# A memory projection moved into the expert stage, deferred weight loads, and two norms joined in one stage, in an fp32 network on one core

### What is the reference?

```python
x = x + g2 * moe_ffn(h2, ...)              # end of the hybrid layer (g2: 1024 factors, made from c)
x = rms(x, final_g)                        # first_block's last norm
# second_block
h = h + _even_mixer(_rms(h, ev_norm), ...) # ev_w_in: 1024 x 1984
h = h + _cross(_rms(h, xa_norm[0]), _rms(mem, xa_mem_norm[0]), xa_wq[0], xa_wkv[0], xa_wo[0])

def _cross(h, mem_n, wq, wkv, wo):
    q = _heads(h @ wq, XA_HEADS)
    k, v = jnp.split(mem_n @ wkv, 2, axis=-1)   # wkv: 1024 x 2048
    ...
```

### What was edited?

1. **Deferred loads.** `weight_loads` no longer issues, within a stage, the loads into the slots of that stage's last items: of the last one where a stage has more than one item, of the last four of `mod1` and `mod2`, of the last three of `moe`. The next stage's SP list begins with them.
2. **Memory side of cross-attention 0.** The norm of the memory is woven into the expert stage: the memory is loaded at step 3, its squares summed at 16 and 17, the root taken at 18 and 20, the factors spread by one product at 23, and the transposes made four at a time at steps 31, 39, 47 and 55. The eight K/V units become plain fp32 units (`memory_unit`): six at the end of the expert stage's PE list, after the last `down`, one in the even layer's norm stage, one in `mlan`. ACT copies their results. Stage `mem_norm0` and stage `xa_kv0` are gone. In the ring the six K/V items stand ahead of `ev_w_in`, the seventh too, the eighth behind it.
3. **g2 earlier.** DVE multiplies each block's output by g2 as it copies it out of PSUM, in two operations of 64 partitions instead of one copy of 128; the shared part is multiplied and added to x at steps 14 and 15; the fetched rows are added to x directly. The four last DVE operations are gone.
4. **One norm for two.** `norm_twice` replaces the final norm, the constants' stage and `ev_norm`: DVE multiplies x by `final_g`, both sums of squares are taken, and the second root is worked out from them (of y's sum, with the first's epsilon carried along). The constants' loads are issued by ACT in the same stage, behind the roots. PE runs the seventh K/V unit behind the transposes and the spread product.
5. Buffers are allocated and closed at other places, so that all of this fits.

```diff
@@ weight_loads @@
+        own = [n for n, item in enumerate(self.w.items) if item[0] == name]
+        late = set(own[-self.LATE.get(name, 1):]) if len(own) > 1 else set()
+
+        def free(n):
+            return n < RING or (self.w.items[n - RING][0] in done and n - RING not in late)
...
-            while w.issued < len(w.items) and (w.issued < RING or w.items[w.issued - RING][0] in done):
+            while w.issued < len(w.items) and free(w.issued):
...
+    LATE = {"mod1": 4, "mod2": 4, "moe": 3}
@@ plan_weights @@
+        for j in range(6):
+            early_kv("moe", j)
+        early_kv("ev_norm", 6)
         ev = d["ev_w_in_2"][0]
         wide("ev_in", "ev_in", ev, False, 0, 1984)
+        early_kv("mlan", 7)
@@ norm_twice, PE and DVE @@
+                    mm.then_inc(turned, 1)
+                    pe.wait_ge(diag_made, 2)
+                    nc.tensor.matmul(ps[:, 4, 0:S], ones, diag[:].rearrange("p t q -> p (t q)"), start=True,
+                                     stop=True).then_inc(spread, 1)
+                    self.memory_unit(pe, 6, 7)
...
+                    dve.wait_ge(landed, 16)
+                    for t in range(TT):
+                        v.tensor_tensor(y[:, t, :], x[:, t, :], g[:], ALU.mult).then_inc(gained, 1)
+                    dve.wait_ge(gained, TT)
+                    ch.step(v.tensor_tensor_reduce(out=sq2[:], in0=y[:, 1, :], in1=y[:, 1, :], scale=1.0, scalar=0.0,
@@ moe, PE @@
+                        elif i in TURN:
+                            pe.wait_ge(xg_made, DC * (i // GRP + 2))
+                            for j in range(2):
+                                for t in range(TT):
...
+                    pe.wait_ge(mem_made, 5)
+                    for j in range(6):
+                        self.memory_unit(pe, j, KV_BANKS[j])
@@ moe, ACT @@
+                        if i == 3:
+                            act.wait_ge(xl_made, TT)
+                            act.dma_start(h2[:], d["mem_2"][0].rearrange("(t p) n -> p t n", p=P)).then_inc(mem_landed, 16)
@@ moe, DVE @@
-                            v.tensor_copy(ob[:, s % 3, :], ps[:, 5 + s % 2, :]).then_inc(ob_made, 1)
+                            for half in range(2):
+                                at_half = slice(half * CAP, (half + 1) * CAP)
+                                scaled = v.tensor_tensor(ob[at_half, s % 3, :], ps[at_half, 5 + s % 2, :],
+                                                       self.g2[at_half, half * 512:(half + 1) * 512], ALU.mult)
+                            scaled.then_inc(ob_made, 1)
...
-                    for t in range(TT):
-                        ch.step(v.tensor_tensor(acc[:, t, :], acc[:, t, :], g2, ALU.mult))
-                        ch.step(v.tensor_tensor(self.x[:, t, :], self.x[:, t, :], acc[:, t, :], ALU.add))
+    def memory_unit(self, pe, j, bank):
+        w.arrived(pe, key)
+        for i in range(2):
+            for k in range(DC):
...
+                mm = nc.tensor.matmul(ps[:, bank, i * S:(i + 1) * S], a, b, start=(k == 0), stop=(k == DC - 1))
+        mm.then_inc(w.filled, 1)
@@ cross @@
-            self.norm_features(f"mem_norm{i}", self.mem, memT, d["xa_mem_norm_2"][i])
+            if i == 1:
+                self.norm_features("mem_norm1", self.mem, memT, d["xa_mem_norm_2"][1])
@@ run @@
-        self.norm("final_g", self.x, None, d["final_g"], tokens=self.x)
```

More of the change, by code:

```diff
@@ L145, in __exit__, with close @@
         return self.ctx.__exit__(*exc)
+    def close(self):
+        for sem in self.sems:
+            self.nc.gpsimd.sem_clear(sem)
+        self.sems = []
+        self.ctx.close()
     def sbuf(self, name, shape, dtype=F32):
@@ L224, in __init__ @@
         self.ctx = ExitStack()
[L225 removed]
+        self.layer, self.scan, self.mixing, self.shifts = ExitStack(), ExitStack(), ExitStack(), ExitStack()
         self.psum = self.ctx.enter_context(nc.psum_tensor("psum", [P, 8, 512], F32))
@@ L612, in column, with count_unit @@
         return self.col[p0:p1, at:at + 1]
+    def count_unit(self, j):
+        w = self.w
+        w.n_filled += 1
+        w.done_at[w.index[(("xa_wkv", 0), j)]] = w.n_filled
+        return w.n_filled
     def norm(self, name, x, dst, gain_dram, modulate=None, out_dram=None, tokens=None, normed=None):
@@ L1281, in rwkv_chunks @@
         self.scan.close()
-        self.mod = self.keep("modulation_2", [P, 4 * D], self.layer, "right")
+        self.g2 = self.keep("gate_2", [P, D], self.layer, "right")
+        self.mod = self.keep("modulation_2", [P, 3 * D], self.shifts, "right")
         with Stage(nc, "rwgn") as s2:
@@ L1973, in _ @@
                             v.tensor_scalar(row[:], rowf[:], -(CAP + 1.0), None, ALU.add).then_inc(row_made, 1)
+                        elif i in (14, 15):
+                            t = i - 14
+                            dve.wait_ge(acc_made, 4)
+                            ch.step(v.tensor_tensor(acc[:, t, :], acc[:, t, :], self.g2[:], ALU.mult))
+                            ch.step(v.tensor_tensor(self.x[:, t, :], self.x[:, t, :], acc[:, t, :], ALU.add))
+                        elif i in (16, 17):
+                            t = i - 16
+                            dve.wait_ge(mem_landed, 32)
+                            ch.step(v.tensor_tensor_reduce(out=acc[:, 0, :], in0=h2[:, t, :], in1=h2[:, t, :], scale=1.0, scalar=0.0,
+                                                           op0=ALU.mult, op1=ALU.add, accum_out=mstat[:, t:t + 1]))
+                            if t == 1:
+                                v.tensor_scalar(mstat[:, 0:2], mstat[:, 0:2], 1.0 / D, 1e-6, ALU.mult, ALU.add).then_inc(mem_summed, 1)
+                                dve.wait_ge(mem_summed, 1)
+                        elif i == 20:
+                            self.inverse_root(dve, ch, mem_rooted, 1, mstat[:, 0:2], mstat[:, 2:4], mstat[:, 4:6])
+                            for t in range(TT):
+                                v.tensor_scalar(mdiag[:, t, :], self.ident[:], mstat[:, 2 + t:3 + t], None,
+                                                ALU.mult).then_inc(mem_diag, 1)
+                        elif i == SPREAD:
+                            dve.wait_ge(mem_spread, 1)
+                            v.tensor_copy(mfactor, ps[:, 3, 0:S]).then_inc(mem_made, 1)
+                            dve.wait_ge(mem_made, 1)
+                        elif i in TURN:
+                            b = TURN.index(i)
+                            dve.wait_ge(mem_turned, b + 1)
+                            for j in range(2):
+                                scaled = v.scalar_tensor_tensor(out=self.memT[:, 2 * b + j, :], in0=ps[:, 3, j * S:(j + 1) * S],
+                                                              scalar=mgain[:, 2 * b + j:2 * b + j + 1], in1=mfactor,
+                                                              op0=ALU.mult, op1=ALU.mult)
+                            scaled.then_inc(mem_made, 1)
                     for n in range(16):
@@ L2089, in even_mixer @@
                 kr, krt = st.sbuf("kr", [P, TT, DH]), st.sbuf("kr_tmp", [P, TT, DH])
-                summed, rooted, steps, ready, turned = (st.sem(x) for x in (
-                    "summed", "rooted", "steps", "ready", "turned"))
+                summed, rooted, steps, ready, turned, unit_made = (st.sem(x) for x in (
+                    "summed", "rooted", "steps", "ready", "turned", "memory_kv_made"))
+                unit_at = self.count_unit(7)
                 with nc.Block() as block:
```

187 lines of the change are left out of this document (151 added, 36 removed).

### Where does the old version spend its time?

How to read it: one execution, slowest core, us unless ns; L and a number is a source line. 1 busy time by engine, 2 the same in 40 slices (tenths; PEclk the granted TensorE clock), 3 DMA queues, 4 the chain that set the end, 5 groups by cost and what they waited for, 6 DMA issues and landing times. The chain is left out here.

```text
span 2349.7 us, 33684 instructions
## 1 busy us (share of the span) xinstructions
PE 1988.3 (85%) x13945; PEld 1557.1 (66%) x13945; DVE 916.1 (39%) x1274; ACT 653.0 (28%) x911; POOL 19.9 (1%) x20
## 2 busy tenths in 40 slices
PE   5869789879989999999963757888998967888997
PEld 3739577666555555555522746878977946878976
DVE  2644464452211111111126454444445445444444
ACT  1311211222111111111101223333543364333543
POOL 0000000000000000000011000000000000000000
PEclk8877889779999999999986868999999989989999
DMA  9370144135999888889974312424554512423551
GB/s 336 135 261 3 54 148 140 40 117 205 420 419 352 352 348 347 347 347 359 358 267 148 117 36 72 144 72 144 180 179 144 180 37 72 144 73 118 187 179 46
DMA packets 203243, 448.00 MB, mean 191 GB/s; under 512 B 13426, under 2 KB 138272, under 8 KB 182612
## 3 DMA queue, kind: packets, MB, share of 16 engines
q1 hardware_dynamic: 177712, 403.14, 46.8%
q10 hardware_dynamic: 23076, 34.33, 4.1%
q0 software_dynamic: 2304, 8.39, 0.9%
HBM read 507.93 MB, written 25.97 MB: 227 GB/s over the span
## 5 line engine op out<-in xcount | busy, mean ns | idle before, releaser
L1755 PE MATMUL psum<-weight_ring,moe_block_tokens_T 128*64 128x256 f32 x1520 | 343.9, 379 | 12.8 <-issue 12.4
L1756 PE MATMUL psum<-weight_ring,moe_block_tokens_T 128*64 128x256 f32 x1520 | 344.3, 380 | 0.0
L1755 PEld LDWEIGHTS psum<-weight_ring,moe_block_tokens_T 128*64 128x64 f32 x1520 | 207.1, 137 | 159.9 <-issue 68.8
L1756 PEld LDWEIGHTS psum<-weight_ring,moe_block_tokens_T 128*64 128x64 f32 x1520 | 207.2, 137 | 0.0
L1775 PE MATMUL psum<-weight_ring,moe_hidden 128*64 128x512 f32 x760 | 183.9, 605 | 0.0
L1814 ACT ACTIVATE moe_gate_up<-psum 128x256 f32<-128x256 f32 x95 | 36.4, 383 | 466.3 <-PE psum L1756 466.3
L1954 DVE TENSOR_TENSOR moe_hidden<-psum,moe_silu 128x128 f32<-128x128 f32 x95 | 27.7, 292 | 314.3 <-ACT moe_silu L1820 314.3
L1960 DVE COPY moe_block_out<-psum 128x512 f32<-128x512 f32 x95 | 65.7, 692 | 214.1 <-PE psum L1775 212.1
L411 PE MATMUL psum<-mlp_operand_high,mlp_weights_high 128*128 128x256 f32 x480 | 136.9, 285 | 0.0
L411 PE MATMUL psum<-mlp_operand_low,mlp_weights_high 128*128 128x256 f32 x480 | 136.0, 283 | 0.0
L411 PE MATMUL psum<-mlp_operand_high,mlp_weights_low 128*128 128x256 f32 x480 | 135.9, 283 | 0.0
(11 more groups left out here) (766 smaller groups left out, 4400.2 us busy)
## 6 DMA issues: line engine op xcount, KB each, us to landing
weight_ring<-in_exp_gate SPq DMA_DIRECT2D x95, 1024.0 KB
weight_ring<-in_exp_up SPq DMA_DIRECT2D x95, 1024.0 KB
weight_ring<-in_exp_down SPq DMA_DIRECT2D x95, 1024.0 KB
weight_ring<-in_mlp_w SPq DMA_DIRECT2D x64, 1024.0 KB
weight_ring<-in_ada_w SPq DMA_DIRECT2D x24, 1024.0 KB
expert_rows<-moe_block_out ACTq DMA_DIRECT2D x190, 128.0 KB, 6.5
weight_ring<-in_w_in SPq DMA_DIRECT2D x23, 1024.0 KB
weight_ring<-in_xa_wkv SPq DMA_DIRECT2D x16, 1024.0 KB
```

Of the source, the lines that this page charges most:

```text
L1755: nc.tensor.matmul(ps[0:CAP, s % 2, 0:FF], x, wg[:, k, :], start=(k == 0), stop=(k == DC - 1))
L1756: mm = nc.tensor.matmul(ps[CAP:P, s % 2, 0:FF], x, wu[:, k, :], start=(k == 0), stop=(k == DC - 1))
```

### How fast was the old version?

| what | value |
|---|---|
| median of 3 runs | 2346.93 us (2344.56 to 2349.36) |
| profiled execution, device time | 2351.6 us |
| its span in the trace | 2349.7 us |
| mean granted TensorE clock | 0.907 of full speed |
| PE busy | 1988.3 us (85%) |
| DVE, ACT, POOL busy | 916.1, 653.0, 19.9 us |
| ring queue (q1) moved | 403.14 MB, 46.8% of 16 DMA engines' span |
| stage `start` | 0 to 48.7 us |
| expert stage | 522 to 1255.7 us |
| final norm, constants, first norm of the even layer | 1255.7 to 1277.8 us |
| memory norm and `xa_kv0` of layer 0 | 1457.4 to 1517.8 us |

### Faster or slower?

Change in run time: -3.1%.

The changed kernel takes 2274.38 us (median of 4 runs, 2268.07 to 2277.23) against 2346.93; the ratio is 0.9687, 95% interval 0.9663 to 0.9711, so 72.6 us less where 78.5 were forecast (2268.4 us). The profiled executions differ by more, 2351.6 to 2268.07, and that has to be kept in mind: the profiled one of the changed kernel is its shortest.

What follows compares the result with a forecast made beforehand. SP's loads were taken to bound two early stages, DMA then PE the experts, with PE idle in the tail and layer 0's K/V stages on the path. Terms sum to -78.5 us from 2346.9: 2268.4 us, range 2258 to 2280.

Steps and rivals of the forecast that it cites:

- K/V stages: Layer 0's memory norm and K/V stages vanish with both barriers: -60.4 us; their work is paid elsewhere.
- Deferred loads of the early stages: `start` and the preparing stage end by ACT, no longer by SP's last four loads: -8.6 and -9.3 us.
- Ordinary stage ends: 0.2 us less idle time at some ten stage ends, a bit more in `ev_in`: -2.4 us, between 0 and -4.
- Memory load: Experts, step 3: 1 MB loaded while DMA engines are full, given back nowhere: +2.4 us.
- Transposes and spread: PE's additions at expert steps 23 to 55, 16 transposes and a spread product: +3.0 us, between 2 and 5.
- Tail: Expert stage's end: six units on PE, DVE last, fetch slowed by ring loads: -1.1 us, between -4.9 and +4.
- Joined norm: One norm stage behind the experts, ended by the seventh unit, 23.0 us instead of 22.1: +0.9 us.
- `ev_in`: The stage finds PE's clock high; its first unit takes 7.1 instead of 10.1 us: -3.0 us.
- equal bytes: Rival, chance 0.11: ring and fetch share the tail by bytes, not pieces; +5.2 us, giving 2273.6.
- full queue elsewhere: Rival, chance 0.07: the next stage waits for its weights instead; early stages give half, 9 us: 2277.4.
- uncovered units: Rival, chance 0.05: PE's K/V units in the tail held up by half their length, 20 us: 2286.
- starved ring: Rival, chance 0.01: stages begin with one item fewer on its way, PE waits in 20 stages: 2388 us.

Runs made afterwards that it cites:

- the third experiment: Changed kernel with three more ring loads deferred from the expert stage to the norm stage: 2276.6 us, against the changed kernel's 2274.38.
- the early gain: Changed kernel with the final norm's gain loaded in the expert stage at step 40, not at the norm stage's start: 2276.59 us; norm stage 18.45 instead of 22.47.
- the first series: First timing of the changed kernel against the kernel before: 2274.38 us against 2346.93, ratio 0.9687.
- the second: The changed kernel timed again, nothing changed, against the kernel before: 2273.37 us, ratio 0.9686.

### Why was the prediction right, point by point?

- **K/V stages, -60.4.** They are gone, and `xa_norm0` follows `ev_out`. But the prediction left out that the memory's norm also loaded ACT's table for the root; `xa_norm0` has to do it now and takes 1.8 us more. So -58.6 in the profiled pair.
- **Deferred loads of the early stages, -8.6 and -9.3.** Measured -8.3 and -7.9 in the profile, -8.3 and -8.6 with the deferred loads alone. ACT ends both stages. The second is up to 1.4 us short: ACT comes to its end 50.7 to 51.5 us into the stage, where its 142.42 of before was 50.2.
- **Ordinary stage ends, -2.4.** The step failed. The 0.2 us between an idle time of 0.58 and one of 0.36 is there, at ten ends as counted, but I took it for a gain of the whole program and left out what the stage behind gives back, and what the deferred load collides with: in `norm2` it delays the gain by 1.7 to 2.0 us. Measured over the last 917 us of the kernel with the deferred loads alone it is 0, and +2.0 in `norm2` and the router of the profiled pair.
- **Memory load, +2.4.** 1.7 over fourteen profiles, 4.7 by the first one alone; the mechanism (1 MB among full engines, given back nowhere) stands.
- **Transposes and spread, +3.0.** Mis-sized: +2.3. (The steps of before took 495.4 us there, not the 495.1 of the prediction.) From block 19 to 94 the step from one copy to the next grew in five places, from 5.69 to 6.12 us each. I had priced 17 products one by one, and the following step hides part of each group.
- **Tail, -1.1.** Measured +0.3, and +0.2 to +0.6 in the other profiles with this tail. DVE is last, 2.8 us behind ACT's copy. The removed operations gave their 5.0 us, but two parts are larger than I had them: the fetch begins 9.6 us behind PE's last `down` (before 8.6), and lasts 35.5 us to the last addition (before 31.1), +4.4 instead of +3.2. Shares by piece, not by bytes, are what the counts and the third experiment show; that the queues take turns of one piece each, as the prediction reads the counts, they do not show, since longer turns of equal length on both sides would give the same. The Trainium skill ("DMA: Bandwidth & Descriptors", "Queues, rings and completion order") has an engine drain a whole packet of many descriptors before it switches; 593 pieces against 597 neither show such turns nor speak against them.
- **Joined norm, +0.9.** 22.5 for 23.0; gain 5.7 (5.2), unit 8.77 (9.1). The term was right within 0.5. The wait for the gain need not be in it: with the early gain the stage is 4.0 us shorter.
- **`ev_in`, -3.0.** Measured -3.4 with the barrier's share: the first unit 7.14 for 10.1, as the earlier trace rows had it.
- **`mlan`, 0.** With `mla_up` behind it 29.7 us after and 29.8 before.

The sum of these as measured, with 1.7 for the memory, is -8.3 - 8.3 + 0 + 2.0 - 58.6 + 1.7 + 2.3 + 0.3 + 0.4 - 3.4 = -71.9 us; the medians differ by 72.6 in the first series and 75.6 in the second. In the profiled pair the two stages of the clock hold 14.8 of the 83.5 us and all others together 68.7.

So the large terms and their mechanisms were right. The ordinary ends with `norm2` (4.4), the table load (1.8), the tail (1.4) and the early deferral (1.3) came out worse than forecast, together 8.9 us. The memory, the transposes, the norm and `ev_in` came out better by 2.3 together. The difference, 6.6, is about the 5.9 by which the medians missed the forecast. The profiled pair, 5 us beyond the forecast, owes that to the clock. That the profiled execution of before stood above its median was noted in the prediction; that one of after could stand 6 us below its own was not.

Of the rivals, equal bytes, full queue elsewhere and uncovered units fell. The starved ring fell too, though deferral costs where a wanted transfer is issued beside the left-over load.

### What carries over to other kernels?

A load that a barrier needn't wait for is worth deferring where the queue is full (3 us of SP each here, 8 us of the stage for four, until ACT was the last), and brought nothing in sum where SP's last issue was short; ask first what the next stage fetches in its first microseconds, and load such a gain earlier instead. When a stage goes, look what it did for the next one beside its result: here a table load of 1.28 us came back. Contention was moved here and not saved: three loads taken from beside the fetch gave 2.8 us there and took 2.5 back in the next two stages. Before a difference between two profiles is explained, compare the granted clock stage by stage: two stages that the change doesn't touch held nearly a fifth of it here.

### What did the runs show of the hardware?

- The same 512 products of the recurrence took 33.9 us at a granted clock near 0.53 (1.2 GHz) or 23.1 to 23.6 at 0.97 to 1.00 (2.4 GHz), in kernels that differ in nothing of that stage. That one kernel does both from run to run is inferred from its times alone. In the kernel before PE had been at 1.00 and busy without a break for the 20 us up to 196, and still was at 0.50 from 203 on. With five products of 128 x 128 (1.4 us) in the stage ahead, at either place, it was high in all five profiles, against two of the nine without them, and the medians of three kernels fell by 4 to 12 us. Why is open; one of the five had the idle time at the barrier as wide as before.
- In the DMA-bound steps of the experts, single blocks took 9.5 to 11.3 us instead of 8.1 in eight of the fourteen profiles, at other blocks in other runs and also without the memory's load; in the one of after PE stood at 0.50 behind 2.8 us of idle time.
- In `norm2`, a load of 1 MB issued 0.02 us ahead of one of 0.5 MB went with 1.7 to 2.0 us more of waiting for the latter.
- ACT's table load of 1.28 us ahead of a root stands in `xa_norm0` where that stage follows `ev_out` (10.5 to 11.0 us for the stage, eleven profiles), and not where the memory's norm and the keys and values come before it (8.9 to 9.4 us, three profiles).
